# Spreading the gates' running sums over partitions through HBM, and an earlier convolution

## The edit

The two jobs `gb` on TensorE become one job, `grow`: two products, one for each chunk, that leave the sums of the 4 heads as 4 rows in 4 partitions. ScalarE copies them to SBUF (GROW), writes them to an internal HBM tensor of 4x256, waits for the write, and reads them back into all 128 partitions (GB, 128 x 1024 values, in the place that KR and VSW take later). VectorE and ScalarE take the decays from GB in SBUF and not from PSUM. On VectorE and ScalarE the job `k` of the second key block now stands ahead of the two `gb` jobs; both silu of the keys stand with it. VectorE's wait for EG before the second chunk is gone.

```diff
--- before.py
+++ after.py
@@ -145,7 +145,7 @@
 
 def orders():
 
-    first = [("ssq",), ("kv1", 0), ("kv1", 1), ("rcol",), ("k", 0), ("gcol",), ("gb", 0), ("gb", 1), ("k", 1), ("kx", 0), ("kx", 1),
+    first = [("ssq",), ("kv1", 0), ("kv1", 1), ("rcol",), ("k", 0), ("gcol",), ("grow",), ("k", 1), ("kx", 0), ("kx", 1),
              ("kk", 0), ("kk", 1), ("kvct", 0), ("kvct", 1), ("vb", 0), ("vb", 1)]
     routed = [("q", 0), ("ss",), ("qyt", 0), ("sk", 0), ("q", 1), ("qyt", 1), ("sk", 1)]
     routed += [*(("rep", j) for j in range(JJ)), ("vout",)]
@@ -158,7 +158,7 @@
         ("r1",), ("s", 2), ("s", 3), ("r1t",), ("kvv", 1), ("sc",), ("vtok", 0), ("x",), ("vtok", 1), ("pt", 0), ("xt",), ("pt", 1),
         ("r0",), ("pt", 2), ("r0t",), ("pt", 3), ("og",), ("pct",), ("o",), ("ot",), ("y", 0), ("y", 1), ("h2t", 0), ("h2t", 1)] + routed
 
-    lead = [first[n] for n in (0, 3, 1, 2)] + first[4:13]
+    lead = [first[n] for n in (0, 3, 1, 2)] + first[4:8] + [("gb", 0), ("gb", 1)] + first[8:12]
     vector = lead + [
         ("w32", 1), ("vb", 0), ("p32", 1), ("vb", 1), ("w32", 2), ("windows",), ("p32", 2), ("vb", 2), ("w32", 3), ("own",), ("p32", 3),
         ("ownr",), ("w32", 4), ("p32", 4), ("c2k",), ("c2v",), ("p5",), ("kcr",), ("gqt", 0), ("gqt", 1), ("vb", 3), ("p6",),
@@ -310,9 +310,12 @@
         PT = [take(S, PT_AT + u * S).rearrange("p (k n) -> p k n", k=NT) for u in range(4)]
 
         XK = take(NT * 4 * DH, TMP2_AT).rearrange("p (t h d) -> p t h d", t=NT, d=DH)
+        KR_AT = top[0]
         KR = take(NT * 4 * DH).rearrange("p (t h d) -> p t h d", t=NT, d=DH)
         VSW = take(NT * 4 * DH).rearrange("p (t h d) -> p t h d", t=NT, d=DH)
+        GB = take(GH * S, KR_AT).rearrange("p (h t) -> p h t", h=GH)
         KT = take(2 * S).rearrange("p (b t) -> p b t", b=2)
+        GROW = KT[:, 0]
         XQ = take(GROUPS * DH + GATES)
         XR, QT, Z = take(P), take(P), take(GD)
         QPO = take(GH * (QHALO + 1)).rearrange("p (h t) -> p h t", h=GH)
@@ -380,6 +383,7 @@
         loads = "first params consts local x fg subk kv0".split()
         load_in = {n: sem(f"{n}_in") for n in loads}
         xkv_in, gk_in = ([sem(f"{n}_in{i}") for i in range(k)] for n, k in (("xkv", len(STEPS)), ("gk", 3)))
+        gb_in = sem("gb_in")
         piece_in = [sem(f"piece_in{i}") for i in range(AHEAD)]
 
         ps_full = sem("ps_full")
@@ -392,7 +396,7 @@
                  "xk_rstd kr_ready xq_mean xq_gain xq_rstd xr_ready gate_exp y_ready kc_mean kc_rstd kcr_ready scm_ready "
                  "pc_ready sm_ready p_ready pn_ready pcn_ready z_ready og_mean og_rstd oc_gdn x1_sq x1_rstd h2_ready "
                  "route_in route_exp rows_ready dots_ready gelu_ready "
-                 "coef_ready vdone out_ready out_done xk_sq").split()
+                 "grow_out coef_ready vdone out_ready out_done xk_sq").split()
         s = {n: sem(n) for n in names}
         row_in = [sem(f"row_in{k}") for k in range(RING)]
         last_in = [[sem(f"last_in{n}_{k}") for k in range(2)] for n in range(ALL - SPLIT)]
@@ -719,11 +723,10 @@
                         mm(b[:, t * 8:t * 8 + 4], const("upper"), gstep[:, t], start=True, stop=True)
                         last = mm(b[:, t * 8 + 4:t * 8 + 8], const("strict"), gstep[:, t], start=True, stop=True)
                     end(last)
-                elif kind == "gb":
-
-                    for h in range(GH):
-                        last = mm(b[:, h * P:(h + 1) * P], gstep[:, T, h:h + 1].to_broadcast([P, P]), const("upper"),
-                                  start=True, stop=True)
+                elif kind == "grow":
+
+                    for t in range(NT):
+                        last = mm(b[0:GH, t * P:(t + 1) * P], gstep[:, t], const("upper"), start=True, stop=True)
                     end(last)
                 elif kind == "kk":
                     pe.wait_ge(s["silu_ready"], 2)
@@ -1012,16 +1015,21 @@
                 elif kind == "gcol":
                     evacuated(act, *job)
                     A(egs, gcs, ACT.Exp).then_inc(s["egs_ready"], 1)
+                elif kind == "grow":
+                    full(act, *job)
+                    release(A(GROW[0:GH], b[0:GH, 0:S], ACT.Copy), *job)
+                    evacuated(act, *job)
+                    act.dma_start(dram["grow"], GROW[0:GH]).then_inc(s["grow_out"], 16)
+                    act.wait_ge(s["grow_out"], 16)
+                    act.dma_start(GB, dram["grow"].partition_broadcast(P)).then_inc(gb_in, 16)
                 elif kind == "gb":
                     if T == 1:
-                        full(act, *job)
-                        A(EG, four(b)[:, :, P - OWN:P], ACT.Exp).then_inc(s["eg_ready"], 1)
+                        act.wait_ge(gb_in, 16)
+                        A(EG, GB[:, :, S - OWN:S], ACT.Exp).then_inc(s["eg_ready"], 1)
                     act.wait_ge(s["darg_ready"], T + 1)
                     if T == 1:
                         A(DU, DU, ACT.Exp).then_inc(s["dexp_ready"], 1)
                     A(DL[:, T], DL[:, T], ACT.Exp).then_inc(s["dexp_ready"], 1)
-                    if T == 1:
-                        silu(0)
                 elif kind == "kk":
 
                     evacuated(act, *job)
@@ -1052,6 +1060,7 @@
                     A(CV[:, 4 + T], CV[:, 4 + T], ACT.Silu).then_inc(s["silu_ready"], 1)
                 elif kind == "k":
                     if T == 1:
+                        silu(0)
                         silu(1)
                 elif kind == "gqt" and T == 1:
                     act.wait_ge(s["qconv_ready"], 1)
@@ -1331,12 +1340,9 @@
                     release(v.tensor_copy(gcs, b[:, 0:16].rearrange("p (t n) -> p t n", t=NT)), *job)
                 elif kind == "gb":
 
-                    full(dve, *job)
                     evacuated(dve, "gcol")
-                    if T == 1:
-                        dve.wait_ge(s["eg_ready"], 1)
-                    release(v.tensor_tensor(four(TMP2), four(b), bc(gcs[:, T, 0:GH], 2, [P, GH, P]), ALU.subtract), *job)
-                    evacuated(dve, *job)
+                    dve.wait_ge(gb_in, 16)
+                    link(v.tensor_tensor(four(TMP2), GB[:, :, T * P:(T + 1) * P], bc(gcs[:, T, 0:GH], 2, [P, GH, P]), ALU.subtract))
                     if T == 1:
                         link(v.tensor_tensor(DU, four(TMP2)[:, :, P - OWN:P], bc(const("nupper"), 1, [P, GH, OWN]), ALU.add))
                     v.scalar_tensor_tensor(DL[:, T], four(TMP2), -1.0, bc(const("nstrict"), 1, [P, GH, P]), ALU.mult, ALU.add)\
@@ -1681,6 +1687,7 @@
     maps = prepare(inputs)
     nc = bacc.Bacc("TRN2", target_bir_lowering=False, num_devices=CORES)
     d = {n: nc.dram_tensor("in_" + n, a.shape, F32, kind="ExternalInput").ap() for n, a in maps[0].items()}
+    d["grow"] = nc.dram_tensor("grow", (GH, S), F32, kind="Internal").ap()
     out = nc.dram_tensor("out", (P, YW), F32, kind="ExternalOutput").ap()
     build(nc, d, out)
     r = run_bass_kernel_spmd(nc, [{"in_" + n: a for n, a in m.items()} for m in maps], core_ids=list(range(CORES)))
```

## The program it belongs to

```python
conv = xp[:, 0:S] * conv_w[0]
for j in range(1, CONV_K):
    conv = conv + xp[:, j:j + S] * conv_w[j]
conv = jax.nn.silu(conv)
q, k, v = jnp.split(conv, 3, axis=-1)
...
g = jnp.cumsum(g.reshape(B, H, N, C), axis=-1)
...
diff = g[..., :, None] - g[..., None, :]
decay = jnp.where(incl, jnp.exp(jnp.where(incl, diff, 0.0)), 0.0)
kb = k * beta[..., None]
a_mat = jnp.where(strict, jnp.einsum('bhnid,bhnjd->bhnij', kb, k) * decay, 0.0)
m = a_mat + jnp.eye(C, dtype=jnp.float32)
u = lax.linalg.triangular_solve(m, v * beta[..., None], left_side=True, lower=True)
```

## The kernel as it stood

| | us |
|---|---|
| time, median of 3 runs (lowest to highest) | 232.71 (231.72 to 232.73) |
| profiled execution, its own time | 230.13 |
| its span in the trace, slowest core (all cores) | 228.3 (223.2 to 228.3) |
| PE busy | 145.1 (64%) |
| DVE busy | 131.9 (58%) |
| ACT busy | 54.3 (24%) |
| POOL busy | 52.3 (23%) |

### One profiled run, no edit

How to read it: one execution, slowest core, us unless ns; L and a number is a source line. 1 busy time by engine, 2 the same in 40 slices (tenths; PEclk the granted TensorE clock), 3 DMA queues, 4 the chain that set the end, 5 groups by cost and what they waited for, 6 DMA issues and landing times.

```text
span 228.3 us, 3854 instructions; the slowest of 8 cores (223.2 to 228.3 us)
## 1 busy us (share of the span) xinstructions
PE 145.1 (64%) x1468; PEld 98.6 (43%) x1468; DVE 131.9 (58%) x424; ACT 54.3 (24%) x131; POOL 52.3 (23%) x70
## 2 busy tenths in 40 slices
PE   8799999999996999999983002653312323333333
PEld 8678898987854668675651001111100101111110
DVE  0351578897995227882259898854454444444462
ACT  2252815235533365662011003000000000000000
POOL 5000000649001000040026760652233350000000
PEclk9999999999999999999999555555555555555555
DMA  6999997999989999989906999999999999999980
GB/s 143 273 323 340 316 335 254 304 300 290 301 254 260 317 301 284 296 301 330 343 14 221 299 280 320 340 342 342 339 342 342 349 337 347 344 336 337 324 345 28
DMA packets 10530, 67.31 MB, mean 295 GB/s; under 512 B 1168, under 2 KB 1808, under 8 KB 3216
## 3 DMA queue, kind: packets, MB, share of 16 engines
q1 hardware_dynamic: 5616, 33.51, 46.6%
q0 software_dynamic: 4896, 33.56, 43.3%
HBM read 66.93 MB, written 0.13 MB: 294 GB/s over the span
## 4 chain that ended last, share of the span: by engine, by line
DMA 35%; PE 34%; DVE 21%; issue 6%; POOL 1%; ACT 1%; SPq 0%; POOLq 0%; DVEq 0%
DMA W<-in_uv,E 30%; PE PS L648 6%; PE PS L695 5%; DMA W<-in_xkv 4%; DVE E L1596 3%; PE PS L957 2%; PE PS L618 2%; PE PS L690 2%; PE PS L640 2%; PE PS L854 2%; PE PS L706 2%; PE PS L931 2%; PE PS L910 2%; PE PS L759 2%; DVE E L1151 1%
## 5 line engine op out<-in xcount | busy, mean ns | idle before, releaser
L957 PE MATMUL PS<-W,E 128*32 128x256 f32 x256 | 30.9, 634 | 71.7 <-DVE E L1582 71.7
L1596 DVE SCALAR_TENSOR_TENSOR E<-W,PS 128x1024 f32<-128x1024 f32 x32 | 38.8, 1220 | 35.5 <-DMA W<-in_uv,E 35.5
L957 PEld LDWEIGHTS PS<-W,E 128*32 128x32 f32 x256 | 9.6, 158 | 92.6 <-DVE E L1582 66.4
L589 POOL DMA_INDIRECT W<-in_uv,E x30 | 28.3, 944 | 36.3 <-PE PS L957 26.9
L1130 ACT ACTIVATE E<-E 128x2 f32<-128x2 f32 x16 | 3.3, 204 | 81.3 <-DVE E L1596 81.3
L511 POOL TENSOR_TENSOR E<-E,MHALF 128x1 f32<-128x1 f32 (+4 forms) x8 | 6.6, 822 | 46.1 <-DVE E L1453 13.2
L690 PE MATMUL PS<-E,W 128*128 128x256 f32 x64 | 15.0, 386 | 0.5 <-ACT E L1082 0.5
L695 PE MATMUL PS<-W,E 128*128 128x256 f32 x64 | 14.9, 383 | 0.2 <-DVE E L1424 0.2
L648 PE MATMUL PS<-E,W 128*128 128x256 f32 x64 | 14.4, 381 | 0.0
L1082 ACT ACTIVATE E<-PS 128x256 f32<-128x256 f32 (+5 forms) x24 | 8.6, 388 | 18.6 <-PE PS L931 8.2
L695 PEld LDWEIGHTS PS<-W,E 128*128 128x128 f32 x64 | 11.9, 190 | 2.2 <-DVE E L1424 0.6
(11 more groups left out here) (277 smaller groups left out, 239.5 us busy)
## 6 DMA issues: line engine op xcount, KB each, us to landing
W<-in_wq SPq DMA_DIRECT2D x8, 1024.0 KB, 6.8
W<-in_own SPq DMA_DIRECT2D x4, 1048.0 KB, 8.0
W<-in_gk SPq DMA_DIRECT2D x4, 1024.0 KB, 20.6
W<-in_w SPq DMA_DIRECT2D x4, 1024.0 KB, 7.3
W<-in_wout SPq DMA_DIRECT2D x4, 1024.0 KB, 7.2
W<-in_kv SPq DMA_DIRECT2D x1, 2048.0 KB, 22.3
W<-in_gq SPq DMA_DIRECT2D x2, 1024.0 KB, 7.6
W<-in_xkv SPq DMA_DIRECT2D x3, 520.0 KB, 9.7
```

Source lines behind the costliest of these rows:

```text
L589: g.indirect_dma_start(pair(n), None, dram["uv"], bass.IndirectOffsetOnAxis(EROW[:, n:n + 1], 0)).then_inc(row_in[n % RING], 16)
L957: last = mm(b[rows(j), 0:YW], COEFZ[:, n], ring(n, 1)[:, j * YW:(j + 1) * YW], start=n == 0, stop=n == ALL - 1)
L1596: v.scalar_tensor_tensor(four(JUNK[n % 2]), four(ring(n, 0)), 1.0, PS[:, k:k + JJ, 0:YW], ALU.mult, ALU.mult, accum_out=DOTS[:, n:n + 1]). ...
```

## Measured

Slower: a run takes 5.8% more time than it did.

| | before | after |
|---|---|---|
| time, median (lowest to highest), us | 232.72 (231.72 to 236.0), 4 runs | 245.84 (244.58 to 246.81), 4 runs |
| ratio, 95% interval | | 1.058 (1.049 to 1.068) |
| profiled execution, span of the slowest core, us | 228.3 (core 1) | 244.4 (core 3) |
| spans of the cores, us | 223.2 to 228.3 | 232.2 to 244.4 |
| VectorE's first decay starts, slowest core, us | 31.36 | 51.13 |

The forecast was 236.0 us, with a range from 233.8 to 238.8. Of the runs of before the one at 236.0 us, and of the runs with filled waits further down the one at 256.53 us (two of its cores at a mean granted clock of 0.69 where the others have 0.77 to 0.78), were slow executions, and the ratios go without them.

The account below looks back on a forecast made before the run. VectorE was taken to set the pace, with TensorE nearly full too. The path grows 3.9 us, about 0.6 us comes back in later TensorE waits: 232.7 + 3.3 = 236.0 us, range 233.8 to 238.8.

Parts of the forecast that it names:

- VectorE sets the pace, and what it waits for reaches the end: At the triangular inverse: its first product waits for VectorE's last key-block step, so VectorE's 3.9 us delay is on the path.
- TensorE's saving is worth nothing: Twelve of sixteen 128-wide TensorE passes go, about 1.5 us of 2.03, but VectorE then has nothing to do until 33.1.
- The order alone gains nothing, and with the sums at hand costs 0.8 us: VectorE's decays would end at 40.4; ScalarE adds 1.1 us, so key norms start near 41.5 against 40.67.
- Write 3 us, read 5 us, landing at 40.3: ScalarE's own queue: writing the rows to HBM takes 3 us, reading 512 KB back 5 us; sums land near 40.3.
- With the sums there at 40.3, the path is 3.9 us longer: VectorE idles 3 us, decays end at 43.5, key norms start at 44.6 instead of 40.67: 3.9 us on the path.
- 0.6 us back in later waits, and nothing else behind the inverse's start: Of the 3.9 us delay, about 0.6 us should come back in later waits of TensorE; no other later term is counted.

## Looking back

### Why the prediction was right in its direction and wrong in its size

The main cause is the time at which the spread sums land. The forecast put it at 40.3 us; on the slowest core it was 50.6, and VectorE, which had nothing else to do, started the decays at 51.13 in place of 31.36. The write to HBM took 5.5 us and the read of 512 KB 13.3. The read was slow because it ran beside the weight loads: with these loads held back until the landing the read took 4.8 us (3.7 to 5.2 on the eight cores, 5.4 to 13.3 beside the loads), and the kernel was 5.2 us slower than before and not 13 (one run, 235.64 against 230.44). The trip through HBM with VectorE's and ScalarE's old order cost as much as the whole change (one run, 245.11 against 230.44).

Point by point:

- *VectorE sets the pace, and what it waits for reaches the end.* Right. In one execution of the changed kernel the decays started from 42.0 to 51.1 us on the eight cores, and the inverse's first product 16.65 to 16.67 us later on each. Against before the inverse started 12.0 us later and the span was 12.3 us longer, on the mean of the cores.
- *TensorE's saving is worth nothing.* Right. It was 1.1 us at the start of the next projections (33.32 against 34.44; forecast 1.5), and TensorE then waited 5.8 and 8.0 us.
- *The order alone gains nothing, and with the sums at hand costs 0.8 us.* The direction was right. Without the trip and with all eight products the new order took 2.1% more (interval 1.4 to 2.7; medians 234.98 against 230.44 us). VectorE loses the decay work that had covered TensorE's second key block (3.4 us idle), the exponentials come behind silu and a load of ScalarE's function table (1.6 us idle in that form), and the clock falls after TensorE's 4.0 us wait.
- *Write 3 us, read 5 us, landing at 40.3.* This is the step that failed: the forecast estimated how long the two transfers take, and on the slowest core these two terms were 5.5 and 13.3 us. The read's 5 us was its time on quiet engines (4.8 measured). I had seen a 128 KB load land after 8.5 us among the weights, and set it aside because it stood behind others in its own queue. A queue of its own didn't spare the read. Issued at 37.35, it moved nothing before 41.1; in 43 to 46 us the two queues shared the engines about evenly. The Trainium skill, "DMA: Bandwidth & Descriptors", section "Queues, rings and completion order", says that each DMA engine alternates between the queues with work, a packet of several descriptors at a time, and that ScalarE's and SyncE's queues sit on the same 16 engines; by that rule a read of 128 pieces of 4 KB finds each of its turns behind weight pieces. The trace agrees in 43 to 46 us, where the queues' shares were 50% and 45%. It doesn't in 37 to 40, where the weights' queue kept the engines busy for 52% of the time only and the read still got no turn. That first wait went with the order of issue: where SyncE had issued 1 MB of weights 0.2 to 1.3 us before the read (six cores) its first packet took 3.3 to 4.0 us and the read 8.8 to 13.3, and where the read was issued first (two cores) 1.0 us and 5.4 and 7.6.
- *With the sums there at 40.3, the path is 3.9 us longer.* Right, given that time. With the weights held back VectorE started the decays at 40.36 on the slowest core and the key norms at 44.88 (forecast 44.6), and took up the keys' products at 47.03, on that core 4.3 us later than before (42.76). The kernel was still 5.2 us slower and not the 3.3 of the forecast, since the next step failed there too: behind a wait of TensorE of 6.5 us the first two rounds of the inverse took 14.5 us on that core, and 12.3 before.
- *0.6 us back in later waits, and nothing else behind the inverse's start.* Both were off; the half clock is a term that the forecast lacks. 3.4 us came back on the slowest core. But TensorE's granted clock stood at half (1.2 GHz) from 55 to past 75 us, behind waits of 5.8 and 8.0 us, and the first two rounds of the inverse took 4.8 us more (2.1 to 2.6 on six of the eight cores). Filling most of those waits with idle products brought back 2 us of the stretch from the first decay to the end of the inverse (60.3 to 58.3, mean of the cores); the kernel's total with it (5.3% over before, interval 4.5 to 6.1) is not apart from 5.8%. The Trainium skill, "TensorE: Matmul & The Clock Gate", section "HAM oscillation — how this bites in real kernels", tells of the same: a wait for DMA throttles TensorE, and the products after it run at half clock. The trace agrees, with 1.92 us for a step that took 1.12.

With the slowest cores set side by side: 14.7 us for the start of the inverse and 4.8 for the clock, less 2.1 and 1.3, is 16.1 us of span. The medians of the times lie only 13.1 apart, since the profiled execution of before took 230.13 us, 2.6 below its median, and that of after 0.4 above its own.

What stays open: what keeps a read's first packet back when weights were issued just ahead of it, why the rest of the read, from its first packet on, then takes 4.4 to 9.6 us where it took 2.4 to 3.8 without the loads, and how much of the write's time is the weights'.

### What to carry to other kernels

A small transfer that an engine waits for is priced from a row of the same stretch with the same neighbours, not from a quiet one: beside a stream of loads, a queue of its own doesn't make it quick (13.3 us against 4.8 here). Look too at what another queue issues just ahead of it: here a read issued behind the next megabyte of weights waited 3.3 to 4.0 us for its first packet, and one issued before it 1.0. Before work is moved through HBM to spare TensorE, ask which engine's wait ends last there; 1.4 us of TensorE's time was bought with 19 us of latency on VectorE's path. And when a change opens waits on TensorE, price the half clock behind them too: here 4.8 us on the slowest core, a third of the delay itself, and 2.1 to 2.6 on most cores.

### What the runs showed of the hardware

- A read of 512 KB issued on ScalarE's queue 0.55 us behind 1 MB of weights on SyncE's moved its first packet 3.8 us after its issue and ended 13.3 us after; in 37 to 40 us, while it waited, the engines as a whole moved only 159 GB/s. Issued 1.1 us ahead of the weights (core 5 of the same execution), it moved its first packet after 1.0 us and ended after 5.4. With no other queue at work it ended after 4.8 us.
- A write of 4 KB to HBM took 5.5 us beside the weights and 4.4 with most of them gone (5.1 to 5.9 and 3.2 to 5.2 over the cores).
- The clock matters by where TensorE's wait stands: one wait of 16.9 us ahead of 14 us of products left the inverse at full clock, and waits of 5.8 and 8.0 us, with 3.8 us of products between them, right ahead of it left it at half for two rounds.
